# Squared lengths by one-column matmuls ahead of the key transposes, another order on VectorE, and separate banks in the last scan

## What was changed

The query transposes are dropped. ScalarE squares queries and keys right after the gate of the head before, ahead of the exponentials of the decays, and TensorE sums each square by a matmul against one column of ones, into a few columns of bank 1, before it transposes the keys. VectorE reads these sums from PSUM. On VectorE the key matrices go ahead of the scan's state and output, the cols_lo subtraction goes behind the values, and the cross blocks are copied out ahead of the sum of directions. In the scan of the last head each direction has its own banks and its own signals, and the result of the head before is brought to features in step 2, in bank 1.

```diff
@@ -380,6 +380,20 @@
             for j in range(3):
                 WHERE[part_of_pair(p, j)] = (p % 2, j, "wcols_loaded", 48 * (BH // 2 + p // 2 + 1))
 
+        def scan_tile(g, kind, d):
+
+            if g < BH - 1:
+                return {"ks": tiles_of(2)[:, d, :], "y": tiles_of(2)[:, 2 + d, :], "qs": tiles_of(3)[:, d, :],
+                        "o": tiles_of(4)[:, 2 * d, :], "state": tiles_of(4)[:, 2 * d + 1, :]}[kind]
+            bk = {"ks": (2, 6), "y": (2, 6), "qs": (3, 7), "o": (4, 5), "state": (4, 5)}[kind][d]
+            return tiles_of(bk)[:, 1 if kind in ("y", "state") else 0, :]
+
+        def scan_count(g, per_head, at, d):
+
+            if g < BH - 1:
+                return per_head * g + at + 1
+            return per_head * g + 2 * at + d + 1
+
         def mixer_over(eng):
             eng.wait_ge(s("x1_added"), 2 * TT)
 
@@ -778,13 +792,14 @@
             def tile(a, t):
                 return a[:, t * P:(t + 1) * P]
 
-            def queries_by_token(h):
-                pe.wait_ge(s("silu_qkv"), h + 1)
+            def norms(h):
+                pe.wait_ge(s("sq_ready"), 2 * h + 2)
                 if h:
                     pe.wait_ge(s("silu_z"), h)
-                for t in range(TT):
-                    last = nc.tensor.transpose(tiles_of(1)[:, t, :], tile(qkv[h % 2][:, 0, :], t), ident[:, :])
-                last.then_inc(s("q_tok_ps"), 1)
+                for w, squared in enumerate((v_r[h % 2], k_tok[h % 2])):
+                    for t in range(TT):
+                        last = mm(bank(1)[:, w * TT + t:w * TT + t + 1], squared[:, t, :], ones[:, 0:1])
+                last.then_inc(s("ss_ps"), 1)
 
             def decays(h, d):
                 if h and d == FWD:
@@ -887,35 +902,45 @@
                 return step if d == FWD else TT - 1 - step
 
             def from_state(g, step):
-                if g or step > 1:
+                alone = g == BH - 1
+                if not alone and (g or step > 1) or alone and step == 1:
                     pe.wait_ge(s("qs_ready"), 6 * g + 2 * (step - 1))
                 for d in (FWD, BWD):
                     t = tile_at(step, d)
                     pe.wait_ge(s("state_ready"), 6 * g + 2 * (step - 1) + d + 1)
-                    mm(tiles_of(2)[:, d, :], tile(qkv[g % 2][:, 1, :], t), state[:, d, :])
-                    last = mm(tiles_of(3)[:, d, :], tile(qkv[g % 2][:, 0, :], t), state[:, d, :])
-                last.then_inc(s("ks_ps"), 1)
+                    mm(scan_tile(g, "ks", d), tile(qkv[g % 2][:, 1, :], t), state[:, d, :])
+                    if alone and step > 1:
+                        pe.wait_ge(s("qs_ready"), 6 * g + 2 * (step - 2) + d + 1)
+                    last = mm(scan_tile(g, "qs", d), tile(qkv[g % 2][:, 0, :], t), state[:, d, :])
+                    if alone or d == BWD:
+                        last.then_inc(s("ks_ps"), 1)
 
             def solved(g, step):
-                if step:
+                alone = g == BH - 1
+                if not step:
+                    pe.wait_ge(s("cross_ready"), g + 1)
+                elif not alone:
                     pe.wait_ge(s("res_ready"), 6 * g + 2 * step)
-                else:
-                    pe.wait_ge(s("cross_ready"), g + 1)
                 for d in (FWD, BWD):
                     t = tile_at(step, d)
-                    last = mm(tiles_of(2)[:, 2 + d, :], tT[g % 2][:, d, t, :],
+                    if alone and step:
+                        pe.wait_ge(s("res_ready"), 6 * g + 2 * (step - 1) + d + 1)
+                    last = mm(scan_tile(g, "y", d), tT[g % 2][:, d, t, :],
                               res[:, d, :] if step else v_r[g % 2][:, t, :])
-                last.then_inc(s("y_ps"), 1)
+                    if alone or d == BWD:
+                        last.then_inc(s("y_ps"), 1)
 
             def out_and_state(g, step):
+                alone = g == BH - 1
                 for d in (FWD, BWD):
                     t = tile_at(step, d)
                     pe.wait_ge(s("vn_ready"), 8 * g + 2 * step + d + 1)
-                    last = mm(tiles_of(4)[:, 2 * d, :], qkd[g % 2][:, d, t, :], vn[:, d, :])
+                    last = mm(scan_tile(g, "o", d), qkd[g % 2][:, d, t, :], vn[:, d, :])
                     if step < TT - 1:
                         pe.wait_ge(s("vs_ready"), 6 * g + 2 * step + d + 1)
-                        last = mm(tiles_of(4)[:, 2 * d + 1, :], k_tok[g % 2][:, t, :], vs[:, d, :])
-                last.then_inc(s("os_ps"), 1)
+                        last = mm(scan_tile(g, "state", d), k_tok[g % 2][:, t, :], vs[:, d, :])
+                    if alone or d == BWD:
+                        last.then_inc(s("os_ps"), 1)
 
             def result_to_features(g, bk):
                 pe.wait_ge(s("tail"), 7 * g + 7)
@@ -940,8 +965,8 @@
                     elif part == 0:
                         proj_pair(0, 0, 12 * half, 12 * half + 12)
 
+                norms(h)
                 keys_by_token(h)
-                queries_by_token(h)
                 key_products(h)
                 if h:
                     solved(g, 0)
@@ -1000,14 +1025,16 @@
                     if step:
                         from_state(g, step)
                     solved(g, step)
-                    if step == 1:
-                        result_to_features(g - 1, 5)
+                    if step == 2:
+                        pe.wait_ge(s("qkva_ready"), 2)
+                        result_to_features(g - 1, 1)
                     proj_pair(0, 1 + step // 2, 12 * (step % 2), 12 * (step % 2) + 12)
                     out_and_state(g, step)
                 scores(0)
                 scores(1)
                 pair_values_by_token(0)
-                result_to_features(g, 5)
+                pe.wait_ge(s("ybT_ready"), g)
+                result_to_features(g, 1)
 
             proj_qkv(0, 0, 0)
             proj_qkv(0, 0, 1)
@@ -1313,12 +1340,11 @@
                     se.wait_ge(s("ybT_ready"), h - 1)
                 A(sz[h % 2], bank(1), ACT.Silu).then_inc(s("silu_z"), 1)
 
-            def square_sums(h, w, bk):
-
-                for t in range(TT):
-                    last = A((v_r[h % 2] if w == 0 else qkd[h % 2][:, 0])[:, t, :], tiles_of(bk)[:, t, :], ACT.Square,
-                             accum_out=sums[:, w, t:t + 1])
-                last.then_inc(s("sq_sums"), 1)
+            def squares(h):
+
+                se.wait_ge(s("silu_qkv"), h + 1)
+                for w, squared in enumerate((v_r[h % 2], k_tok[h % 2])):
+                    A(squared, split(qkv[h % 2][:, w, :], (TT, P)), ACT.Square).then_inc(s("sq_ready"), 1)
 
             def decays(h):
                 for d in (FWD, BWD):
@@ -1330,10 +1356,10 @@
                 A(oms[:, 1, :], oms[:, 0, :], ACT.Sqrt).then_inc(s("oms_root"), 1)
 
             def query_state(g, step):
-                se.wait_ge(s("ks_ps"), 3 * g + step)
                 for d in (FWD, BWD):
                     t = step if d == FWD else TT - 1 - step
-                    A(o_dir[:, d, t, :], tiles_of(3)[:, d, :], ACT.Copy, scale=gk[:, EG + d, g, t:t + 1])\
+                    se.wait_ge(s("ks_ps"), scan_count(g, 3, step - 1, d))
+                    A(o_dir[:, d, t, :], scan_tile(g, "qs", d), ACT.Copy, scale=gk[:, EG + d, g, t:t + 1])\
                         .then_inc(s("qs_ready"), 1)
 
             def evac_powers(h, n):
@@ -1373,9 +1399,6 @@
                         cols_to_hi_part(FIRST_K)
 
                 se.wait_ge(s("k_tok_ps"), h + 1)
-                square_sums(h, 1, 5)
-                se.wait_ge(s("q_tok_ps"), h + 1)
-                square_sums(h, 0, 1)
                 A(k_tok[h % 2], tiles_of(5), ACT.Copy).then_inc(s("k_tok_ready"), 1)
                 se.wait_ge(s("scalars_ready"), 8 * h + 1)
                 A(rt[:, :, :], ss[:, :, :], ACT.Sqrt).then_inc(s("rt_ready"), 1)
@@ -1403,9 +1426,10 @@
                 se.wait_ge(s("t_nat_ps"), h + 1)
                 A(t_nat, blocks_of(3, 2 * P), ACT.Copy).then_inc(s("t_nat_ready"), 1)
                 silu_z(h)
+                if nxt:
+                    squares(h + 1)
+                    decays(h + 1)
                 cols_to_hi_part(part_of_z(h) + 2)
-                if nxt:
-                    decays(h + 1)
 
             def last_scan():
                 g = BH - 1
@@ -1425,6 +1449,7 @@
                 evac_raw(0, part)
                 cols_to_hi_part(part + 2)
             silu_qkv(0)
+            squares(0)
             decays(0)
             for h in range(BH):
                 head(h)
@@ -1743,8 +1768,9 @@
             def key_scalars(h):
 
                 b = h % 2
-                dve.wait_ge(s("sq_sums"), 2 * h + 2)
-                V.tensor_scalar(ss[:, :, :], sums[:, :, :], EPS, None, ALU.add).then_inc(s("scalars_ready"), 1)
+                dve.wait_ge(s("ss_ps"), h + 1)
+                V.tensor_scalar(ss[:, :, :].rearrange("p w t -> p (w t)"), bank(1)[:, 0:2 * TT], EPS, None, ALU.add)\
```

(28 more changed lines are left out.)

## The program it belongs to

```python
h = rms_norm(x, norm1_w)
(qa, ka, va, qkv_b, z_b, a_f, a_b, b_f, b_b, gate_a, gate_b) = split(h @ w_in)
y_a = dilated_attention_branch(qa, ka, va)            # 8 heads of 64
# gated DeltaNet branch, per head
q, k, v = split(silu(centred_depthwise_conv(qkv_b, conv_w)))
q = l2_normalize(q) * 128 ** -0.5                     # q / sqrt(sum(q*q) + eps)
k = l2_normalize(k)
# S_t = exp(g_t) (I - beta_t k_t k_t^T) S_(t-1) + beta_t k_t v_t^T ;  o_t = S_t^T q_t
o = scan_forward(q, k, v) + scan_backward(q, k, v)
y_b = rms_norm(o, gdn_norm_w) * silu(z_b)
x = x + (sigmoid(gate_a) * (y_a @ w_branch_a) + sigmoid(gate_b) * (y_b @ w_branch_b)) @ w_out
x = x + moe_ffn(rms_norm(x, norm2_w))                 # top 4 of 32 experts
out = rms_norm(x, norm_f_w)
```

## The kernel as it stood

| | before |
|---|---|
| time, median of 3 runs | 2268.86 us |
| the profiled execution | 2268.54 us, span 2266.8 us |
| TensorE matmuls (PE) | 2044.0 us busy, 90% |
| VectorE (DVE) | 1648.8 us busy, 73% |
| ScalarE (ACT) | 1201.5 us busy, 53% |
| chain that ended last | PE 38%, DVE 26%, DMA 22%, ACT 7%, issue 6% |

### Its profile

One profiled execution on the slowest core, in us unless ns is written; L12 is line 12 of the kernel. 1 busy time (PEld: TensorE's weight loads), 2 busy tenths in 40 slices (PEclk: granted clock), 3 DMA queues, 4 the chain that ended last, 5 costly groups with the idle time before them and its releaser, 6 DMA issues.

```text
span 2266.8 us, 32571 instructions
## 1 busy us (share of the span) xinstructions
PE 2044.0 (90%) x12813; PEld 1643.0 (72%) x12813; DVE 1648.8 (73%) x1744; ACT 1201.5 (53%) x1167; POOL 189.1 (8%) x223
## 2 busy tenths in 40 slices
PE   6898888888899999867999999999999999999980
PEld 5777777777566787755788877787778777777860
DVE  3666666656666434358889898898989898988974
ACT  4443333332244322224677767677777777776751
POOL 1111111110000000000001101010101111000002
PEclk8999999998899999968999999999999999999995
DMA  4111111110121334235999999999999999999965
GB/s 115 29 39 38 39 39 38 38 29 2 28 61 33 103 97 127 116 133 206 346 378 368 375 371 370 372 380 368 367 376 371 372 362 370 373 374 364 373 251 195
DMA packets 165074, 498.05 MB, mean 220 GB/s; under 512 B 11959, under 2 KB 85815, under 8 KB 132183
## 3 DMA queue, kind: packets, MB, share of 16 engines
q1 hardware_dynamic: 153463, 454.82, 55.4%
q0 software_dynamic: 6912, 25.17, 2.9%
q10 hardware_dynamic: 4608, 16.78, 1.8%
HBM read 475.76 MB, written 20.97 MB: 219 GB/s over the span
## 4 chain that ended last, share of the span: by engine, by line
PE 38%; DVE 26%; DMA 22%; ACT 7%; issue 6%; SPq 0%; DVEq 0%; POOL 0%; POOLq 0%; ACTq 0%
PE ps L661 36%; DMA arena<-in_w_gate_up_dram 15%; DVE w L2103 14%; DMA arena<-in_w_down_dram 7%; ACT w L1522 5%; DVE xgT L2195 1%; DVE xs L2310 1%; DVE arena L1777 1%; PE ps L1051 1%; DVE arena L2182 1%; DVE cols_lo L1655 1%; DVE arena L1804 1%; DVE arena L2213 1%; DVE actT L2199 0%; DVE arena L1706 0%
## 5 line engine op out<-in xcount | busy, mean ns | idle before, releaser
L2103 DVE TENSOR_TENSOR w<-arena,w 128x2048 fp32r<-128x2048 f32 x384 | 869.7, 2285 | 134.0 <-ACT w L1522 133.0
L1522 ACT ACTIVATE w<-arena 128x2048 fp32r<-128x2048 f32 x384 | 734.6, 1917 | 336.0 <-DMA arena<-in_w_gate_up_dram 201.4
L661 PE MATMUL ps<-w,xgT 128*128 128x512 f32 x3072 | 725.4, 395 | 1.1 <-DVE w L2103 1.0
L661 PEld LDWEIGHTS ps<-w,xgT 128*128 128x128 f32 x3072 | 573.7, 189 | 141.3 <-issue 17.0
L661 PE MATMUL ps<-w,actT 128*128 128x512 f32 x1536 | 365.1, 395 | 27.4 <-DVE w L2103 12.8
L661 PEld LDWEIGHTS ps<-w,actT 128*128 128x128 f32 x1536 | 287.3, 190 | 93.2 <-DVE w L2103 19.8
L602 POOL TENSOR_TENSOR waited<-ones 128x1 f32<-128x1 f32 x65 | 51.1, 786 | 1494.7 <-PE ps L1152 1005.8
L661 PE MATMUL ps<-hT_hi,cols_lo 128*128 128x512 f32 x480 | 140.8, 394 | 0.0
L661 PE MATMUL ps<-arena 64*64 64x64 f32 (+4 forms) x1056 | 124.0, 289 | 4.3 <-DVE arena L1815 2.5
L661 PEld LDWEIGHTS ps<-hT_hi,cols_lo 128*128 128x128 f32 x480 | 90.1, 189 | 19.7 <-DVE cols_lo L1655 0.2
L661 PE MATMUL ps<-hT_hi,whi 128*128 128x512 f32 x352 | 101.6, 429 | 1.9 <-ACT whi L1263 1.9
(11 more groups left out here) (291 smaller groups left out, 2344.2 us busy)
## 6 DMA issues: line engine op xcount, KB each, us to landing
arena<-in_w_gate_up_dram SPq DMA_DIRECT2D x256, 1024.0 KB, 7.0
arena<-in_w_down_dram SPq DMA_DIRECT2D x128, 1024.0 KB, 7.1
arena<-in_w_in_dram SPq DMA_DIRECT2D x60, 512.0 KB, 5.4
expert_rows<-arena ACTq DMA_DIRECT2D x32, 512.0 KB, 8.4
xs<-in_x_dram SPq DMA_DIRECT2D x8, 512.0 KB, 4.8
arena<-in_w_branch_b_dram SPq DMA_DIRECT2D x8, 512.0 KB, 6.1
arena<-in_w_out_dram SPq DMA_DIRECT2D x2, 2048.0 KB, 7.7
arena<-in_w_branch_a_dram SPq DMA_DIRECT2D x8, 256.0 KB, 5.7
```

Source lines behind the costliest of these rows:

```text
L661: return nc.tensor.matmul(o, lhsT, rhs, start=start, stop=stop, **kw)
L1522: A(w_hl[b][0], w_raw[b], ACT.Copy).then_inc(s(f"hi_ready{b}"), 1)
L2103: V.tensor_tensor(w_hl[b][1], w_raw[b], w_hl[b][0].bitcast(F32), ALU.subtract)\
```

## Measured

The edit hardly moved the run time (-0.47%).

The changed kernel takes 2258.23 us (median of 7 runs, 2255.94 to 2268.87) against 2272.82 us (7 runs) of the kernel before, run beside it: ratio 0.9953, 95% interval 0.9933 to 0.9973. It is faster, but by less than the 20 us or so that were forecast: 14.6 us by the two medians, 10.7 us by the ratio.

A forecast was written before the change was run, and what follows sets the result against it. It took the heads to be bound by a chain alternating between TensorE and VectorE; 17 us from seven boundaries, about 1.6 and 1 us from the last scan and 1 us from the first head made some 20 us: 2248 us, range 2240 to 2258.

The forecast's parts named there:

- the term of 2.4 us for each of seven boundaries of heads, 17 us: At each head's start: key transposes begin 2.4 us earlier, counted as gain at seven boundaries, 17 us.
- The copy of the cross blocks ahead of the sum lets the key transposes start 2.4 us earlier: At a head's start: copy ends near 303.9 instead of starting at 305.44; transposes start near 304.0 instead of 306.44.
- The eight one-column matmuls: On TensorE ahead of the key transposes: estimated at 1.1 us, filling the idle gap rather than lengthening it.
- Seven boundaries: Between heads: 22.0 us of waits for the copy over seven heads; 2.4 us counted for each of seven boundaries.
- The sum of directions runs where VectorE waited anyhow: On VectorE at a head's start: the sum now runs under the key products, where VectorE waited anyhow.
- cols_lo ahead of the residual uses up what the missing query transposes and the masked products would give: Before the residual: the 1.22 us subtraction offsets the dropped 1.06 us query transposes and 9.7 us of masked-product waits.
- The first head gives 1 us: In the first head: a gain of 1 us, added to the sum.
- The last scan gives 1.6 and 1 us: Last scan: the 2.52 us copy wait shrinks by about 1.6 us; separate banks and signals give about 1 us.
- The way to the other side: Rival in the heads: TensorE waits as long later, matmuls and squares add 1 us a head, 2276 us; slower 0.04.

The follow-up runs named there:

- The swap alone: Kernel before, with only the copy of the cross blocks moved ahead of the sum of directions: 2258.38 us, 0.9919 of the kernel before.

## Review

### Why the prediction was wrong

The forecast was 2248 us, 2240 to 2258; the kernel measured 2258.23 us, 0.9953 of before (0.9933 to 0.9973), and 0.9927 when run again. The direction was right; of some 20 us that were forecast 14.6 us came by the medians and 10.7 us by the ratio.

A period of a head runs from one cross product (the matmuls that join the halves of the inverse) to the next. **The step that failed is the term of 2.4 us for each of seven boundaries of heads, 17 us: in the two profiled executions the seven periods gave 5.96 us. The main cause, at work at every boundary but the first, is that VectorE took over the path at a head's start. TensorE's key products start 3.0 us earlier, but the second solve of the scan (the solve of its second step), for which TensorE now waits 1.9 us in each head for VectorE, starts only 1.69 us earlier: 17.51 instead of 19.20 us behind the cross product, the mean of six boundaries.** From the second solve to the next cross product both kernels take the same time while TensorE's clock is full there (43.2 us in the middle heads), so a period gains what that solve gains. With both hold-ups on VectorE taken away (GpSimd's masks left out in heads 1 to 7, which then use the masked decays of head 0, and cols_lo put into VectorE's idle time), the solve started at 13.98 instead of 17.50 us, a head's period settled at 57.87 instead of 61.40 us, and the time was 2240.76 us against 2259.67 us of the changed kernel in the same set of runs. Part of that, 1.65 us of the 3.5 us a head, came because TensorE's clock stayed full; see step 7.

Seven times 2.4 us are 16.8 us. Where the 10.84 us between that and the 5.96 us lie:

| place | us short |
|---|---|
| the second solve of six boundaries: 10.12 us earlier together, not 14.4 us (VectorE) | 4.28 |
| from the second solve to the next cross product, two heads: 46.12 instead of 43.22 us and 44.11 instead of 42.77 us (TensorE's clock) | 4.24 |
| the boundary of heads 0 and 1, where no sum stood ahead of the copy: 0.08 us, not 2.4 us | 2.32 |

In the trace of the second measurement of the same kernel the first two rows are 4.8 and 7.1 us: VectorE's part is nearly the same, the clock's varies from run to run. Outside the seven periods the first head lost 2.07 us instead of giving 1 us, and the last scan gave 4.34 us instead of 2.6 us.

1. *The copy of the cross blocks ahead of the sum lets the key transposes start 2.4 us earlier: right in kind, mis-sized.* They started 1.74 us behind the cross product instead of 3.49 us, so 1.75 us earlier. The eight one-column matmuls had been put at 1.1 us; they are 16 records of TensorE, took 1.95 us at the full clock and so set when the transposes start. With the swap put into the kernel before by itself, the transposes started at 1.04 us, as forecast. That the scan's first product came 2.40 us earlier in the mean of six boundaries, the very figure of the forecast, is a coincidence: 1.75 us from the transposes, more from the query transposes that are gone, and less from the clock and the waits of steps 3 and 7.

2. *Seven boundaries: one too many.* Between heads 0 and 1 there is no sum yet in front of the copy, and the wait there was 1.05 us before. The total of 22.0 us over seven had hidden this: six of 3.49 us and one of 1.05 us. That first period grew from 58.98 to 60.24 us: a stretch at the lower clock (granted clock 0.50 from 174.3 to 177.6 us) now lies ahead of its last cross product.

3. *The sum of directions runs where VectorE waited anyhow: wrong.* Behind the copy it runs beside GpSimd's mask products. Two of its operations, with both inputs in SBUF, went from 0.69 to 1.65 us, and the masks from 1.27 to 1.72 us; the reduction, with one input, stayed at 0.69 us. The sum thus took about 5.2 us instead of 3.4 us, and only then came key scalars and new values. The new values started 8.4 to 8.9 us behind the cross product in five boundaries, hardly earlier than the 8.7 to 9.4 us before. In the kernel before TensorE reached the scan's first product at 10.7 to 12.0 us, late enough not to wait. The Trainium skill (SBUF — State Buffer, section "Who interferes with whom") says that a VectorE instruction with two SBUF inputs contends with a GpSimd instruction that reads SBUF, and that `tensor_reduce` never does on this chip; the trace agrees, 0.69 to 1.65 us for the one and 0.69 us unchanged for the other. With the masks left out alone, a period with its key products at the lower clock was 60.67 instead of 61.40 us.

4. *cols_lo ahead of the residual uses up what the missing query transposes and the masked products would give: right in kind.* TensorE waits 1.9 us for the residual in each head, 13.4 us, against 9.7 us for the masked products before. The sizes did not balance even in the forecast, 1.22 us against 1.06 us and 1.4 us a head. And it was taken as the price of the change, but it was a choice of place: with cols_lo moved ahead of the values, where VectorE waits anyway, the wait fell to 5.8 us and the kernel measured 2246.61 us, 0.9867 of before.

5. *The first head gives 1 us: wrong in sign.* With no head before it, the matmuls wait for the squares behind the first gate, and then run at the lower clock (3.57 us). The stretch from that gate to the first cross product grew from 49.08 to 51.15 us.

6. *The last scan gives 1.6 and 1 us: the first right, the second too small.* The wait for the copy fell from 2.52 to 0.95 us. From the cross product of the last head to the last reduction the time fell by 4.34 us, of which 1.57 us are this wait.

7. *TensorE's clock was not in the sum.* Most periods hold a stretch in which the granted clock is at its lower level, 1.2 GHz, and where it falls differs from head to head. Before, TensorE stood idle for 3.49 us and then made its key products at 0.53 to 0.77 of full clock (2.96 and 4.11 us in two boundaries). In the changed kernel two stretches over key products show both cases; PEclk is the granted clock as a share of the full 2.4 GHz:

```profile
...
core 0: us, PE busy (x) PEld busy (x) DVE busy (x) ACT busy (x) POOL busy (x), PEclk, DMA share, GB/s
...
247.00:249.50 2.50, 2.50 (x15) 2.16 (x14) 2.43 (x3) 0.85 (x1) 2.50 (x2) 1.00 0.00 0
...
368.90:372.60 3.70, 3.70 (x13) 3.02 (x12) 3.60 (x4) 2.22 (x3) 3.70 (x3) 0.55 0.00 0
...
```

The 0.55 stretch cost next to nothing in this kernel: key products took 2.34 us at the full clock and 4.0 us at the lower one, but in the heads with the full clock TensorE then waited 1.8 to 1.9 us for the new values, and the second solve came at 17.8 to 17.9 us instead of 17.5 us. So VectorE's chain and the lower clock each put the scan's first product near 8.9 us: with the masks left out alone it still started at 8.86 us where the key products ran at the lower clock. With masks and cols_lo out of VectorE's way the clock did count: the second solve came at 15.63 us with the key products at the lower clock and at 13.98 us at the full one. Where a low stretch fell behind the second solve, the time from there to the next cross product was longer (44.1 to 46.1 us), and with two such stretches a period was 64.7 us instead of 61.4 us, once in one trace and twice in another. What decides where the stretch falls, and why it stayed away with masks and cols_lo gone, was not tested.

The parts do not add. The swap alone, in the kernel before, measured 2258.38 us (0.9919), and all of the change but the swap 2264.88 us (0.9950); together they are 0.9953 and 0.9927. Both act on the same idle time of TensorE ahead of the key products: the swap starts the transposes earlier, the one-column matmuls fill it. How much of the gain belongs to the part without the swap is open within the intervals; that the two do not sum is not.

The way to the other side that the forecast named (the sum ahead of the key scalars and cols_lo ahead of the residual, TensorE waiting later what it no longer waits earlier, 2276 us) named both waits that then showed; at the second solve they took back 4.3 of 14.4 us, not all.

### What to carry to other kernels

When a wait of the engine that sets the time is removed, find the next instructions on it that wait for another engine, and date that engine's whole new chain from the same mark: here TensorE had its key products 3.0 us earlier, and VectorE's chain let 1.7 us of it through. Work moved out of an idle slot must be checked against what runs beside it at the new time, GpSimd above all for VectorE operations with two SBUF inputs. The count of a wait (22.0 us, 7 times, longest 3.5) is not its mean times seven boundaries: look at each. And before two stages are compared, see whether the granted clock was the same in both: with masks and cols_lo out of VectorE's way, 1.65 us of the 3.5 us gained in a head were the clock's.

### What was not expected of the hardware

- Eight one-column matmuls in float32 are 16 records and took 1.95 us at the full clock, and 3.57 us at the lower one in the first head: no cheaper than transposes of the same tiles (four took 0.63 us at the full clock).
- VectorE and GpSimd slow each other in both directions: 0.69 to 1.65 us and 1.27 to 1.72 us. VectorE's product of 128x8 elements (line L1781, two SBUF inputs) took 1.02 us beside GpSimd, where the same product took 0.16 us with GpSimd idle in the kernel before.
- The low stretch of TensorE's clock at a boundary moves by several microseconds with small changes of order: in one kernel it hit the key products, where it was hidden behind VectorE, in another (cols_lo ahead of the values) the products ahead of the cross product, where it lengthened the period by about 1.3 us.
